# A hybrid encoder layer on eight cores: norm, rope tables and projections as one pipeline by token blocks, and gate and up items in the last beats of the middle stage

### What is the reference?

```python
h = rms_norm(x, g_mix_pre)
aq, ak, av, dqkv, dgate, dalpha, dbeta = split(h @ w_in)          # 3472 columns with rope's swapped copies
mix = concat(window_attention(rope(aq), rope(ak), av), gated_deltanet(dqkv, dgate, dalpha, dbeta)) @ w_out
x = x + rms_norm(mix, g_mix_post)
c = cross_attention(rms_norm(x, g_cross_pre), rms_norm(mem, g_mem))     # 4 heads, 256 memory tokens
x = x + rms_norm(c, g_cross_post)
gu = rms_norm(x, g_ffn_pre) @ w_gate_up                                 # 2 x 2816 columns
x = x + rms_norm((silu(gu[:2816]) * gu[2816:]) @ w_down, g_ffn_post)
```

### Which lines change?

The phases norm_a, rope_t and proj become one. SP loads the positions second, then 18 tiles (16 of x, 2 of mem) through four buffers. DVE does the sine angles, tiles 0 to 3, the cosine angles, and then goes along PE's 36 units, which are ordered by blocks of 512 tokens: four q units, one k unit, four token units. After a q unit PE transposes one tile of the next block (in the last block, of mem). Units use three pairs of banks, transposes the other two banks. The k, gate and v weights get buffers of their own. alb, dtb and a table row are loaded only from phase mem on (their lines in SP's program stay behind `begin(sp, "mem")`), and mem's norms are gone from that phase.

In the beats 25 to 30, PE does fourteen half items (one of 7 items for 512 tokens, 16 matmuls): one at a beat's start, one at its end, three each in beats 29 and 30; ffn starts at item 7, with no phase barrier. The third norm of tiles 10 to 15 moves from beat t + 13 to the start of beat t + 14, and their cross projections all use one pair of banks. w_gu's buffers now lie where w_out was, so their first loads are issued at beat 17; w_dn goes into w_cq's place at beat 22 (2 MB), and the rest of it as seven loads of two chunks between w_gu's loads in the first half. The first w_gu loads of the second half stand ahead of the residual adds. The first down projection of a half waits for the last product only at its last chunk. `sg` has two buffers instead of three.

```diff
+        xbn = [A.alloc("xb%d" % i, [128, D], F32) for i in range(4)]
...
+        wkr = A.alloc("wkr", [128, 8, 256], BF16)
+        wgt = A.alloc("wgt", [128, 8, 512], BF16)
+        wva = A.alloc("wva", [128, 8, 256], BF16)
...
+        UNITS = []
+        for n4_ in range(4):
+            UNITS += [("q", j, n4_) for j in range(4)] + [("k", 0, n4_)] + [("tok", 4 * n4_ + i, 0) for i in range(4)]
+        def next_tile(x):
+            if x[0] != "q":
+                return None
+            t = 4 * (x[2] + 1) + x[1]
+            return t if t < 18 else None
...
+        def dve_scale(dve, t):
+            sc = t % 32
+            rs = small[:, 2 * sc + 1:2 * sc + 2]
+            dve.wait_ge(n_sq, t + 1)
+            dve.reciprocal(out=rs, in_=rs).then_inc(n_rec, 1)
+            if t >= 3:
+                dve.wait_ge(n_tr, t - 2)
+            dve.wait_ge(n_rec, t + 1)
+            dve.scalar_tensor_tensor(out=hbn[t % 3], in0=xbn[t % 4], scalar=rs, in1=gbc if t < 16 else gmem, op0=ALU.mult, op1=ALU.mult).then_inc(n_h, 1)
+        def dve_turned(dve, t):
+            if t % 2 == 1:
+                dve.wait_ge(n_tr, t + 1)
+                dve.tensor_copy(out=hT_at(t), in_=bankb(7)).then_inc(n_evd, 1)
+        def pe_turn(pe, t):
+            pe.wait_ge(n_h, t + 1)
+            if t >= 2:
+                pe.wait_ge(n_eva if t % 2 == 0 else n_evd, t // 2)
+            for c in range(8):
+                i = pe.transpose(out=bankb(6 + t % 2)[:, c, :], in_=hbn[t % 3][:, c * 128:(c + 1) * 128], identity=identb)
+            i.then_inc(n_tr, 1)
...
+        def pe_units(pe):
+            for t in range(4):
+                pe_turn(pe, t)
+            for k, x in enumerate(UNITS):
+                kind, j, n4 = x
+                b_ = 2 * (k % 3)
+                if kind == "q" and j == 0:
+                    pe.wait_ge(n_eva, 2 * n4 + 2)
+                    pe.wait_ge(n_evd, 2 * n4 + 2)
...
+                unit_free(pe, k)
+                if kind == "tok":
+                    for c in range(8):
+                        pe.matmul(out=bank(b_), lhsT=hT[:, c, TS[j]], rhs=wgt[:, c, :], start=c == 0, stop=c == 7)
+                        ins = pe.matmul(out=bank(b_ + 1)[:, 0:144], lhsT=hT[:, c, TS[j]], rhs=wva[:, c, 0:144], start=c == 0, stop=c == 7)
+                    ins.then_inc(tk_mm, 1)
+                else:
+                    for h in range(2):
+                        w_ = wsl[h][:, :, TS[j]] if kind == "q" else wkr[:, :, TS[h]]
+                        for c in range(8):
+                            ins = pe.matmul(out=bank(b_ + h), lhsT=w_[:, c, :], rhs=hT[:, c, CS[n4]], start=c == 0, stop=c == 7)
+                    ins.then_inc(rp_mm, 1)
+                    t = next_tile(x)
+                    if t is not None:
+                        pe_turn(pe, t)
...
-            return 0 if t % 2 and t >= 5 else 1
+            return 0 if t % 2 and 5 <= t < 10 else 1
+        FILL = [(g_, p_) for g_ in range(25, 29) for p_ in (0, 2)] + [(29, 0), (29, 2), (29, 0), (30, 2), (30, 0), (30, 2)]
+        NFI = len(FILL) // 2
+        def fills(g, half):
+            hs = [h for h, (b_, p_) in enumerate(FILL) if b_ == g]
+            return hs[:1] if half == 0 else hs[1:]
+        def n2_off(t):
+            return 13 if t < 10 else 14
+        def n2_tiles(g):
+            return [t for t in range(NT) if t + n2_off(t) == g]
...
-                for i in range(NFF):
+                for i in range(NFI if tg == 0 else 0, NFF):
                     m = NFF * tg + i
                     w_ = wg[i % 2]
                     pe.wait_ge(d_w0 if i % 2 == 0 else d_w1, 16 * (tg * 11 + i // 2 + 1))
-                    if i >= 2:
+                    if m < NFI + 2:
+                        pe.wait_ge(f_at, 2 * NFI)
+                        pe.wait_ge(m_te, len(TSEQ))
...
-                    ins.then_inc(f_gu, 1)
-                pe.wait_ge(f_at, 2 * NFF * (tg + 1))
-                pe.wait_ge(d_wd, 48)
+                    ins.then_inc(f_gu, 2)
+                pe.wait_ge(f_at, 2 * NFF * (tg + 1) - 2)
+                pe.wait_ge(d_wd, 128)
                 for tt in range(8):
                     k = tg * 8 + tt
...
+                    for c in range(NFF):
+                        if tt == 0 and c == NFF - 1:
+                            pe.wait_ge(f_at, 2 * NFF * (tg + 1))
+                        for hf in range(2):
+                            ins = pe.matmul(out=ep_pair(k)[:, CS[hf]], lhsT=aT[c][:, TS[tt]], rhs=wd[c][:, CS[hf]], start=c == 0, stop=c == NFF - 1)
+                    ins.then_inc(ep_mm, 1)
...
             for g in range(MB):
+                for h in fills(g, 0):
+                    pe_fill(pe, h)
...
-                    if c_ >= 5:
+                    if c_ >= 10:
+                        pe.wait_ge(m_s2, c_)
+                    elif c_ >= 5:
...
+                for h in fills(g, 1):
+                    pe_fill(pe, h)
...
+        def pe_fill(pe, h):
+            i, nn, pr = h // 2, h % 2, FILL[h][1]
+            if h == 0:
+                pe.wait_ge(m_s2, 10)
+                pe.wait_ge(m_te, TNO[("t3", 7)] + 1)
+            if pr == 2:
+                pe.wait_ge(m_oc, 16)
+            if nn == 0:
+                pe.wait_ge(d_w0 if i % 2 == 0 else d_w1, 16 * (i // 2 + 1))
+            last = [k for k in range(h) if FILL[k][1] == pr]
+            if last:
+                pe.wait_ge(f_at, last[-1] + 1)
+            for a_ in range(2):
+                for c in range(8):
+                    ins = pe.matmul(out=bank(2 * pr + a_), lhsT=wg[i % 2][:, c, a_, :], rhs=h3T[:, c, CS[nn]], start=c == 0, stop=c == 7)
+            ins.then_inc(f_gu, 1)
...
+            for t in range(4):
+                act_square(act, t)
+                if t:
+                    act_turned(act, t - 1)
             act.wait_ge(d_cst, 32)
             act.wait_ge(r_v, 8)
             act.activation(out=sinT, in_=rr, func=AF.Sin, scale=cc[:, 1:2]).then_inc(r_t, 1)
             act.wait_ge(r_v, 15)
             act.activation(out=cosT, in_=rr, func=AF.Sin).then_inc(r_t, 1)
...
+            for n4 in range(4):
+                ts = [t for t in range(4 * n4 + 4, 4 * n4 + 8) if t < 18]
+                for t in ts[:2]:
+                    act_square(act, t)
+                act_turned(act, ts[0])
+                for t in ts[2:]:
+                    act_square(act, t)
+                for t in ts[2:3]:
+                    act_turned(act, t)
+                for t in range(4 * n4, 4 * n4 + 4):
+                    act.wait_ge(tk_mm, t + 1)
+                    act.activation(out=gate_s[:, t, :], in_=bank(2 * (UNO[("tok", t, 0)] % 3)), func=AF.Silu).then_inc(tk_a, 1)
...
+        def act_gate(act, h, src, made):
+            act.wait_ge(f_gu, made)
+            if h >= 2:
+                act.wait_ge(f_at, h - 1)
+            act.activation(out=sg[h % 2], in_=src, func=AF.Silu).then_inc(f_sg, 1)
...
+                for t in n2_tiles(g):
+                    if n2_off(t) == 14:
+                        act_n2(act, t)
+                for h in fills(g, 0):
+                    act_gate(act, h, bank(2 * FILL[h][1]), h + 1)
...
+            dve_angle(dve, 2, False)
+            dve.wait_ge(d_gbc, 16)
+            for t in range(4):
+                dve_scale(dve, t)
+                if t:
+                    dve_turned(dve, t - 1)
+            dve_turned(dve, 3)
+            dve.tensor_scalar(out=ang, in0=ang, scalar1=PI / 2, scalar2=None, op0=ALU.add).then_inc(r_v, 1)
+            dve_angle(dve, 9, True)
+            for k, x in enumerate(UNITS):
...
+                t = next_tile(x)
+                if t is not None:
+                    if t == 16:
+                        dve.wait_ge(d_gm, 16)
+                    dve_scale(dve, t)
+                if k == 0:
+                    dve.wait_ge(r_t, 2)
+                i = rope_no(x)
                 dve.wait_ge(rp_mm, i + 1)
                 if i >= 2:
                     dve.wait_ge(rp_ad, i - 1)
...
+                dve.tensor_tensor(out=ropeA[i % 2], in0=bank(b_), in1=cosT[:, CS[n4]], op=ALU.mult).then_inc(rp_ev, 1)
+                dve.tensor_tensor(out=ropeB[i % 2], in0=bank(b_ + 1), in1=sinT[:, CS[n4]], op=ALU.mult).then_inc(rp_ev, 1)
+                if t is not None:
+                    dve_turned(dve, t)
...
+        def dve_product(dve, h, src):
+            dve.wait_ge(f_sg, h + 1)
+            dve.tensor_tensor(out=aT[(h // 2) % NFF][:, CS[h % 2]], in0=src, in1=sg[h % 2], op=ALU.mult).then_inc(f_at, 1)
...
+            pool.dma_start(out=wkr, in_=kview(w_inr, 1024, 1280)).then_inc(d_wk, 16)
+            pool.wait_ge(n_h, 2)
+            pool.dma_start(out=wgt, in_=kview(w_inr, 2816, 3328)).then_inc(d_wgt, 16)
+            pool.dma_start(out=wva[:, :, 0:144], in_=kview(w_inr, 3328, 3472)).then_inc(d_wva, 16)
...
                     for i in range(2):
```

(27 more changed lines are left out.)

371 lines of the change are left out of this document (122 added, 249 removed).

### What does the profiler show before the change?

The page is one execution under the profiler, slowest core; times in us unless marked ns, Lnnn a source line. Parts: engine busy times, 40 slices in busy tenths (PEclk is TensorE's granted clock), DMA queues, the critical chain, the costliest instruction groups (busy, mean ns, idle before and its releaser), DMA issues.

```text
span 1686.3 us, 25066 instructions; the slowest of 8 cores (1669.7 to 1686.3 us)
## 1 busy us (share of the span) xinstructions
PE 1318.1 (78%) x8355; PEld 677.6 (40%) x8355; DVE 618.4 (37%) x1008; ACT 647.6 (38%) x1351; POOL 544.9 (32%) x455
## 2 busy tenths in 40 slices
PE   1239572666999789988758788766799998899997
PEld 1114241111444467767523344332344443344443
DVE  2463122001344378888624456443112111111111
ACT  3310031553566179988633455543111111111111
POOL 0003251555343168899823122112100013000022
PEclk9999795555999999999878899978899999899999
DMA  7410404001250000000357100221444301444301
GB/s 165 143 38 1 45 1 60 0 1 16 36 76 1 1 2 3 3 3 2 50 128 173 38 13 1 51 50 26 87 75 75 62 38 51 86 75 75 50 38 63
DMA packets 36761, 80.31 MB, mean 48 GB/s; under 512 B 4986, under 2 KB 18566, under 8 KB 36510
## 3 DMA queue, kind: packets, MB, share of 16 engines
q0 software_dynamic: 25872, 46.44, 17.6%
q1 hardware_dynamic: 10766, 32.27, 6.1%
HBM read 116.54 MB, written 8.59 MB: 74 GB/s over the span
## 4 chain that ended last, share of the span: by engine, by line
PE 57%; ACT 11%; POOL 9%; issue 8%; DVE 7%; DMA 6%; SPq 1%; ACTq 0%; POOLq 0%; DVEq 0%
PE pb L597 18%; PE pb L612 9%; PE pb L749 5%; PE pb L487 4%; PE pb L789 3%; ACT arena L1024 3%; DMA arena<-x 2%; PE pb L699 2%; PE pb L500 2%; ACT arena L996 2%; PE pb L877 2%; POOL arena L1528 2%; POOL arena L1576 1%; DVE arena L1317 1%; DMA arena<-w_gu 1%
## 5 line engine op out<-in xcount | busy, mean ns | idle before, releaser
L597 PE MATMUL pb<-arena 128*128 128x512 bf16 x1408 | 309.7, 383 | 16.5 <-DMA arena<-w_gu 15.2
L597 PEld LDWEIGHTS pb<-arena 128*128 128x128 bf16 x1408 | 138.6, 99 | 187.3 <-issue 25.0
L612 PE MATMUL pb<-arena 128*128 128x512 bf16 x704 | 155.6, 385 | 4.8 <-DVE arena L1308 4.8
L1308 DVE TENSOR_TENSOR arena<-pb,arena 128x512 bf16<-128x512 f32 x88 | 56.7, 686 | 269.8 <-ACT arena L1017 269.8
L1017 ACT ACTIVATE arena<-pb 128x512 bf16<-128x512 f32 x88 | 47.8, 594 | 244.9 <-PE pb L597 244.9
L1122 ACT CAST arena<-pb 128x512 bf16<-128x512 f32 x224 | 124.2, 603 | 15.1 <-PE pb L881 10.7
L487 PE MATMUL pb<-arena 128*128 128x512 bf16 x320 | 73.4, 394 | 49.3 <-ACTq L953 37.2
L1559 POOL DMA_DIRECT2D arena<-w_gu x42 | 22.2, 530 | 270.4 <-PE pb L597 270.4
L612 PEld LDWEIGHTS pb<-arena 128*128 128x128 bf16 x704 | 69.6, 99 | 90.8 <-issue 10.4
L877 PE MATMUL pb<-arena 128*128 128x128 bf16 x896 | 86.8, 219 | 23.7 <-DVE arena L1414 19.0
L749 PE MATMUL pb<-arena 128*128 128x512 bf16 x384 | 87.7, 388 | 6.4 <-POOL arena L1482 6.4
(11 more groups left out here) (224 smaller groups left out, 2427.9 us busy)
## 6 DMA issues: line engine op xcount, KB each, us to landing
arena<-w_gu POOLq DMA_DIRECT2D x44, 512.0 KB, 5.1
arena<-x SPq DMA_DIRECT2D x32, 512.0 KB, 3.6
out<-arena SPq DMA_DIRECT2D x16, 512.0 KB, 2.6
arena<-w_inr POOLq DMA_DIRECT2D x6, 1024.0 KB, 16.5
arena<-w_ckv POOLq DMA_DIRECT2D x4, 1024.0 KB, 11.2
arena<-w_dn POOLq DMA_DIRECT2D x2, 2048.0 KB, 13.6
arena<-w_cq POOLq DMA_DIRECT2D x1, 2048.0 KB, 19.3
arena<-w_co POOLq DMA_DIRECT2D x2, 1024.0 KB, 9.7
```

What stands on the lines that cost most here:

```text
L597: ins = pe.matmul(out=bank(B + 2 * a_ + nn), lhsT=w_[:, c, a_, :], rhs=h3T[:, c, CS[tg * 2 + nn]], start=c == 0, stop=c == 7)
L612: ins = pe.matmul(out=p2[:, CS[hf]], lhsT=lhs(c), rhs=w_(c)[:, CS[hf]], start=c == 0, stop=c == nk - 1)
```

### What were the times without the change?

| | us |
|---|---|
| median of 3 runs (1685.45 to 1692.38) | 1691.31 |
| the profiled execution: its own time | 1687.87 |
| its span on the slowest core (1669.7 to 1686.3 over the cores) | 1686.3 |
| PE busy, share of the span | 1318.1, 78% |
| DVE, ACT, POOL busy | 618.4, 647.6, 544.9 |

### What was expected?

Bound: PE idling behind norm and rope tables, later behind ACT, VectorE and POOL in the beats and at feed-forward holes. Savings 64.3 + 1.3 + 24.7 + 16.3 = 106.6 off 1687.9 give 1581.3, as median 1585 us; own range 1567 to 1602.

### What happened to the run time?

The kernel now needs 6.4% less time.

The changed kernel takes 1584.14 us (median of 4 runs, the lowest 1574.18) where the kernel before takes 1688.38 on the same chip; the ratio is 0.9363, 95% interval 0.9308 to 0.9419. Ratios go by the fast runs, without those in which some cores ran at a lower granted clock and the time was longer (1612.30 here, 1680.59 in experiment 1, 1714.30 in experiment 7). The forecast was 1585. That the total met it is luck, as its parts missed: the front, up to the attention, came out some 12 us better than forecast, and the stretch from the first beat to the first down projection some 11 us worse.

What follows compares the result with a forecast made beforehand.

Steps and rivals of the forecast that it cites:

- (a) to (d): Front: pos landing, sine angles, tiles 0 to 3, then cosine angles and tile 4's scale; PE flows from 56.4 us.
- The weight loads cost nothing: Front: k, gate and v weights, in own buffers, issued by about 30 us, needed at about 70; cost 0.
- (e): Front, PE's flow to the memory stage: units, turns and cold start 112.5 us, plus block starts, port and tail; ends 180.5.
- Cold start: Start of PE's flow in the front: first 16 matmuls take 6.30 us instead of 3.5, costing 2.8.
- Port: Front: VectorE's scales wait for POOL's adds at the shared SBUF port; 0 to 17.8 us, taken as 4.
- block starts: Front: ACT's square stands behind the last Silu, so PE waits 1.8 us at three blocks, 5.4 in all.
- The first rival: Front goes at VectorE's pace, scale, rope and lock exceeding PE's 4.05 us: 1600 to 1650, likeliest 1612; chance 0.2.
- Part 2: Memory stage: mem's two norms gone, -4.3 us, late alb and dtb loads +3; together -1.3.
- I take 3: Memory stage: VectorE's first operation waits for late alb and dtb; bounds 0 and 7.9 us, taken as 3.
- Part 3: Fourteen half items in the beats from 25 on: item 7 begins at 1218.0 instead of 1242.7 us, -24.7.
- Part 4: Around the down projections: holes ahead of them and of the second half shrink, w_dn loads cost 1; -16.3 us.
- The slower rival: PE's clock stays low in the front's units and the beats: +172 us, 1757; chance 0.04.

Runs made afterwards that it cites:

- experiment 1: Changed kernel without the half items, last beats' bank pairs, waits and norm offsets put back: 1594.67 us, ratio 0.9461 to the kernel before.
- experiment 7: Changed kernel with the first half item's Silu and product ahead of the tile's norm in beats 25 to 29: profiled run 1566.40 us.
- experiment 5: Changed kernel with k, gate, v weights and three late-needed loads issued later, and tile 4 squared ahead of the cosine Sin: one run, 1571.08 us.
- Experiments 8: Changed kernel with only alb and dtb loaded early, ahead of the memory stage's barrier, into columns of the small tile: single run 1576.46 us.
- 9: Changed kernel with only POOL's copy moved from the memory stage's beginning to the attention stage, behind two weight loads: single run 1575.47 us.
- 12: Changed kernel with reordered front loads, each block's first square ahead of Silus, paired Silus, early alb and dtb, late POOL copy: 1556.08 us, ratio 0.9245.
- experiments 3: Changed kernel with Square in place of Silu for the half items' gate, so the output is wrong: one run, 1568.54 us.
- experiment 2: Changed kernel waiting for all products before down projections, second half's first weights again behind POOL's residual adds: 1593.38 us, ratio 0.9458.

### Why was the prediction right in sum, and where it was not?

- **(a) to (d), the start of the flow: 56.4 forecast, 51.65 measured.** The mechanism was as described, three sizes were not. pos landed at 9.70 instead of 12.5, with several loads in flight already. Tiles 0 to 3 took 10.9 us and waited for no x, 2 saved. The chains of VectorE came out as read from the rows (12.85 for the sine). "The weight loads cost nothing" failed for the q weights, which landed at 44.16; the chain that ends with the scale of tile 4 hid it. With that cover shortened, in experiment 5, they are the next thing PE waits for.
- **(e), the flow: 124.1 forecast, 117.4 measured (51.65 to 169.1 on core 3).** Cold start 0 instead of 2.8, since unit 0, late, ran just ahead of the flow; that was luck of this core, as cores 0 and 6 paid 2.5 and 2.1 us. Port 1.2 instead of 4; block starts 1.76 instead of 1.8. The first rival, VectorE's pace, didn't come. As I read the rows, a scale loses up to 1.05 us and the slack of 0.4 to 0.8, with what VectorE makes up in the units without a meeting, takes nearly all of it.
- **Part 2: -1.3 forecast, -3.4 measured.** The late dtb does delay VectorE by 3.2 us, but "I take 3" should not have been added, as it also lets POOL's copy pass first, which had cost as much; what remains is the norms' 4.3, of which 3.4 show; the spread of this stage is 38.1 to 39.5. Experiments 8, 9 and 12 show that the load and the copy must move together to win 2.6.
- **Part 3: -24.7 forecast; this is the step that failed.** I wrote of the table loads that they cost "at most 4 x 1.2 = 5; I take 0, since the lag adds up to less than one beat". The period was nearly right (12.1 us estimated, 11.84 measured); setting its cost to nothing was not. A lag costs nothing only if nobody waits for it later; here it came out as 3.79 us of hole at beat 30, 1.7 of slow matmuls and two smaller waits ahead of it, 6.5 in all, more than the bound of 5 (6.7 and 6.5 by experiments 3 and 7). PE's own path was right within 1.6 us. Experiment 1 puts the whole edit at 17.5 us.
- **The beats up to 25** took 293.7 us on the median core and 303 on cores 2 and 3, where it was 289 before on the median core; the forecast had them unchanged. The kernels of the experiments, which share these beats with the changed kernel, show 289 to 295 on the median core. Between 826 and 945 us of the changed kernel the granted clock was 0.80 on core 2, 0.81 on core 3 and 0.93 to 0.96 on the others, and cores 2 and 3 end 6 to 17 us behind the six others. In the run of 1574.18, where no core stands out (spans of 1566.6 to 1572.6), the time is 9 us shorter, so part of what brought the total to 1585 is these two cores. What lowers the clock, and on which core, was not found, and whether the change has a part in it stays open.
- **Part 4: -16.3 forecast, 17.3 of it the two edits that experiment 2 undoes,** which puts them at 16.0 (15.1 by stages). The w_dn loads (1 forecast, 0 to 8) make PE wait for w_gu in the first half: 0.60, 0.27, 1.32 and 0.22 us on core 3, 0.25 and 0.21 on core 0.
- **The slower rival** needed a low clock in the units; PE ran at 1.00 from 51.7 to 169 on core 3. No slow unit follows the waits of 1.76 us at block starts; slow matmuls do follow the hole of 3.79 in the beats and, on cores 0 and 6, the waits of 3.74 and 3.99 ahead of tile 4.

### What carries over to other kernels?

Where an engine is filled with new work, write down each other engine's period in that stretch: here one that was a tenth longer (11.84 against 10.80 us) presented the lag at the end, and the order of one queue, two Silus next to each other, was the cure. A late load and a port conflict at the same place can hide each other, so that mending either one alone shows nothing. A sum that comes out right says little about its terms; compare stages, not totals.
